# Own rows of a decoder layer in plain float32 on column tiles of 64, with the sample row's products shared between TensorE and VectorE

## The edit

From the gates on, a tile is one block of 128 rows by all 1024 columns. Nothing is split there: for each tile TensorE makes two plain float32 products of the 64 own prompt rows, one for each half of the columns, on two column tiles of 64, so that a result is [128 x 512] with the left half of the columns on partitions 0 to 63 and the right half on 64 to 127. The sample row is left out of these. Its products for one half of the tiles are made by VectorE (weights x scalar of the partition, summed over tiles in `sample_sums`); for the other half TensorE makes, per pair of tiles, four products on column tiles of 32, and folds VectorE's sums in by two products with ones. The sample's result is copied by ACT (`zs`) and turned into columns by four small products (`gz`), and everything that follows for the sample works on [128 x 8]. Own rows now work on [128 x 512] in DVE and ACT. The weight ring gets two more slots (`more`) from the gates on; a slot there is free once TensorE and, where it takes part, VectorE have used both tiles. The order of the branches becomes b, a, c, `out` and `up` are no longer cut into interleaved halves, and the root of the mean square comes from products with constants. Earlier stages keep their form.

```diff
+for _kind, _blocks, _chunks in (("g0", KC, 1), ("g1", KC, 1), ("g2", KC, 1), ("b", 4, 1), ("a", 4, 1), ("c", 2, 1), ("out", KC, 1), ("up", KC, DFF // D), ("down", FF, 1)):
+    for _n in range(_chunks):
+        cut(_kind, _n, _blocks, D)
 NT = len(TILES)
 NPAIR = NT // 2
-RING, HIGHS = 6, 5
+RING, MORE, HIGHS = 6, 2, 5
...
+def by_tensor(u):
+
+    kind, _, kc, _, _ = TILES[u]
+    return kind in FLAT and (kind == "c" or kc % KC >= (2 if kind in ("a", "b") else 4))
...
+SLOT, REUSES = [], []
+for _n in range(NPAIR):
+    REUSES.append(_n - RING if _n < FLAT_AT else _n - RING - MORE)
+    SLOT.append(RING + _n - FLAT_AT if FLAT_AT <= _n < FLAT_AT + MORE else _n % RING if _n < RING else SLOT[REUSES[_n]])
+SLOT_USE = [sum(SLOT[m] == SLOT[n] for m in range(n)) for n in range(NPAIR)]
...
+        xo = place("xo", [P, KC, OWN])
...
+            def sample_terms(u):
+
+                kind, n, kc, _, _ = TILES[u]
+                k = FLATS.index((kind, n))
+                total, x_ = sample_sums[k % 2], sample_input(kind, kc)
+                await_raw(dve, u)
+                await_sample_input(dve, kind, n, kc)
+                if FIRST[kind, n] == u:
+                    if k < 2:
+                        dve.wait_ge(v_out, 16)
+                        await_taken(dve, "so3")
+                    else:
+                        dve.wait_ge(group_done, GROUP_COUNT[LAST[FLATS[k - 2]]])
+                    nc.vector.tensor_scalar(total[:], raw(u), x_, None, ALU.mult).then_inc(sample_used, 1)
+                else:
+                    dve.wait_ge(sample_used, SAMPLE_COUNT[u] - 1)
+                    stt(total[:], raw(u), x_, total[:], ALU.mult, ALU.add).then_inc(sample_used, 1)
...
-            def whole(kind, kc):
-
-                if kind == "up":
-                    return hg[:, kc - 4, :]
-                if kind in ("a", "b"):
-                    return {"a": convy, "b": osb}[kind][:, kc, :]
-                if kind == "down":
-                    return hidw[:, 4 * WHOLE_HIDDEN.index(kc // 4) + kc % 4, :]
-                return {"out": mixw}.get(kind, xw)[:, kc - WHOLE[0], 0:W]
...
-                src, at = {"c": (bins, 8), "a": (bins, 0), "b": (bins, 4), "out": (mixs, 0), "up": (hgs, 0),
-                           "down": (hids, 0)}.get(kind, (xm, 0))
...
+            def project_flat(u):
+
+                kind, _, kc, _, _ = TILES[u]
+                chunk = chunk_of(u)
+                await_raw(pe, u)
+                if u == FIRST[chunk]:
+                    if kind == "g0":
+                        pe.wait_ge(xo_made, 1)
+                    elif kind == "b":
+                        await_taken(pe, "so3")
+                        await_taken(pe, "dred")
+                    elif kind == "a":
+                        pe.wait_ge(cb_made, 2)
+                    elif kind == "c":
+                        await_taken(pe, "lo")
+                    elif kind in ("out", "up"):
+                        await_taken(pe, {"out": "tm", "up": "th"}[kind])
+                if kind == "down" and kc % KC == 0:
+                    await_taken(pe, f"tu{kc // KC}")
+                out = bank_of(u)
+                for e in range(2):
+                    ins = mm(out[rows_of(e), :], own_rows(kind, kc), raw(u)[:, COLS * e:COLS * e + COLS], u == FIRST[chunk], u == LAST[chunk],
+                             tile_position=(0, HD * e))
+                ins.then_inc(tile_done, 1)
+                if u in GROUPS[chunk]:
+                    sample_group(u, chunk)
...
+            def sample_group(u, chunk):
+
+                kind, n = chunk
+                groups, k = GROUPS[chunk], FLATS.index(chunk)
+                opens, folds = u == groups[0], u == groups[-1] and kind != "c"
+                out = open_bank(pe, f"zs{k}") if opens else bank["Z0"]
+                if folds:
+                    pe.wait_ge(sample_used, SAMPLE_COUNT[u])
+                    for e in range(2):
+                        mm(out[32 * e:32 * e + 32, :], ones[:, 0:32], sample_sums[k % 2][:, COLS * e:COLS * e + COLS], opens, False,
+                           tile_position=(0, 32 * e))
+                for i in range(2):
+                    kc = TILES[u - 1 + i][2]
+                    await_sample_input(pe, kind, n, kc)
+                    x_ = sample_input(kind, kc).to_broadcast([P, 32])
+                    for e in range(2):
+                        row = 64 * i + 32 * e
+                        ins = mm(out[row:row + 32, :], x_, raw(u - 1 + i)[:, COLS * e:COLS * e + COLS], opens and not (folds and i == 0),
+                                 u == groups[-1], tile_position=(0, row))
+                ins.then_inc(group_done, 1)
...
+            def sample_columns(k):
+
+                await_taken(pe, f"zs{k}")
+                out = open_bank(pe, f"gz{k}")
+                for j in range(4):
+                    ins = mm(out[:, 2 * j:2 * j + 2], sample_row[:, P * j:P * j + P], half, True, True)
+                ins.then_inc(full(f"gz{k}"), 1)
...
+                before, landed = REUSES[n], w_in[SLOT[n]]
+                if before >= 0 and SLOT[n] == SLOT[before]:
+                    sp.wait_ge(tile_done, 2 * before + 2)
+                    if before >= FLAT_AT:
+                        if by_tensor(2 * before):
+                            sp.wait_ge(group_done, GROUP_COUNT[2 * before + 1])
+                        else:
+                            sp.wait_ge(sample_used, SAMPLE_COUNT[2 * before + 1])
+                elif n >= FLAT_AT:
...
-            def hidden_low(n):
-                if n in WHOLE_HIDDEN:
-                    return
-                dve.wait_ge(hid_hi, sum(m not in WHOLE_HIDDEN for m in range(n + 1)))
-                part = hids[:, hidden_at(n):hidden_at(n) + 4]
-                tt(part[:, :, 1, :], usq[:, n % 2], part[:, :, 0, :].bitcast(F32), ALU.subtract).then_inc(hid_lo, 1)
...
+            sample_row_out(len(FLATS) - 1)
+            await_taken(act, ("down", 0))
+            nc.scalar.activation(square[:], h[:], ACT.Square, accum_out=ystat[:, 0:1]).then_inc(ysq_made, 1)
+            await_taken(act, f"gz{len(FLATS) - 1}")
+            act.wait_ge(ysq_made, 1)
+            nc.scalar.activation(square[:, 0:KC], h_s[:], ACT.Square, accum_out=ystat[:, 1:2]).then_inc(ysq_made, 1)
+            rough_root(ystat, "ss1", yroot_made)
...
-                project(u)
+                if TILES[u][0] in FLAT:
+                    project_flat(u)
+                else:
+                    project(u)
                 run(PLAN[u])
+            run(PLAN[NT])
```

More of the change, by code:

```diff
@@ L65, in cut @@
         TILES.append((kind, chunk, k, per, width))
+FLAT = ("g0", "g1", "g2", "b", "a", "c", "out", "up", "down")
 for _kind in ("sk", "sq"):
@@ L71 @@
 REST = NG * GH * HD - COLS
-for _kind, _own in (("sv", [("dq", 0, COLS, k) for k in range(0, KC, 2)]),
-                    ("dk", [("dq", 1, REST, 0), ("dq", 1, REST, 4), ("dk", 1, REST, 0), ("dk", 1, REST, 4)]),
-                    ("dv", [("dv", 1, REST, 0), ("dv", 1, REST, 4)])):
+for _kind, _own in (
+        ("sv", [("dq", 0, COLS, k) for k in range(0, KC, 2)]),
+        ("dk", [("dq", 1, REST, 0), ("dq", 1, REST, 4), ("dk", 1, REST, 0), ("dk", 1, REST, 4)]),
+        ("dv", [("dv", 1, REST, 0), ("dv", 1, REST, 4)])):
     for _i, _k in enumerate(range(0, KC, 2)):
@@ L113, with is_whole @@
 WHOLE = (7,)
-WHOLE_HIDDEN = (7,)
 HALVED = 2
-def is_whole(kind, kc):
-    if kind == "down":
-        return kc // 4 in WHOLE_HIDDEN
-    return kind in ("a", "b") and kc in (2, 3) or kind not in ("a", "b", "c") and kc in WHOLE
+def is_whole(kc):
+    return kc in WHOLE
 def split_columns(u):
     kind, n, k0, k, width = TILES[u]
+    if kind in FLAT:
+        return 0
     if (kind, n) in KV_USES:
         return KC * P
-    return width * sum(not is_whole(kind, k0 + i) for i in range(k))
-def hidden_at(n):
-    return 4 * sum(m not in WHOLE_HIDDEN for m in range(n))
+    return width * sum(not is_whole(k0 + i) for i in range(k))
 def columns_of(kind, n):
@@ L141, in columns_of @@
         return P * n, P
-    if kind == "down" and n:
-        return COLS // 2 * (n + 1), COLS // 2
+    if kind in FLAT:
+        return D * n, D
     return COLS * n, COLS
@@ L167 @@
 SPLIT_COUNT = {u: sum(v <= u for v in SPLIT_TILES) for u in range(NT)}
+SPLIT_AT = {u: s for s, u in enumerate(SPLIT_TILES)}
+FLATS = [chunk for chunk in FIRST if chunk[0] in FLAT]
+FLAT_AT = FIRST["g0", 0] // 2
+def by_tensor(u):
+    kind, _, kc, _, _ = TILES[u]
+    return kind in FLAT and (kind == "c" or kc % KC >= (2 if kind in ("a", "b") else 4))
+SAMPLE_COUNT = {u: sum(TILES[v][0] in FLAT and not by_tensor(v) for v in range(u + 1)) for u in range(NT)}
+GROUP_COUNT = {u: sum(by_tensor(v) for v in range(u + 1)) // 2 for u in range(NT)}
+GROUPS = {chunk: [u for u in range(FIRST[chunk] + 1, LAST[chunk] + 1, 2) if by_tensor(u)] for chunk in FLATS}
+SLOT, REUSES = [], []
[3 more added lines that the diff above has]
```

(92 more changed lines are left out.)

463 lines of the change are left out of this document (220 added, 243 removed).

## The program it belongs to

```python
def rmsnorm(x, g):
    xf = x.astype(jnp.float32)
    xf = xf * lax.rsqrt(jnp.mean(xf * xf, axis=-1, keepdims=True) + RMS_EPS)
    return (xf * g.astype(jnp.float32)).astype(x.dtype)

def in_projection(h, norm_g, w_in, b_gate):
    xn = rmsnorm(h, norm_g)
    parts = jnp.split(xn @ w_in, SPLIT_POINTS, axis=-1)
    gates = tuple(jax.nn.sigmoid(parts[9 + i] + b_gate[i]) for i in range(N_BRANCH))   # 3 x [1024 x 1024]
    return parts[0:3], parts[3:6], parts[6:9], gates

# y_a = conv branch @ [512 x 1024], y_b = stick-breaking attention @ [512 x 1024],
# y_c = dilated attention @ [256 x 1024]

def merge_and_mlp(h, gates, y_a, y_b, y_c, w_out, norm_mlp_g, w_up, w_down):
    mixed = gates[0] * y_a + gates[1] * y_b + gates[2] * y_c
    h = h + mixed @ w_out                                     # [1024 x 1024]
    hn = rmsnorm(h, norm_mlp_g)
    return h + jnp.square(jax.nn.relu(hn @ w_up)) @ w_down    # [1024 x 4096], [4096 x 1024]

y_prompt = rmsnorm(h_p, norm_final_g)
y_sample = rmsnorm(h_s, norm_final_g)
```

## The kernel as it stood

| | before |
|---|---|
| time, median of 3 (lowest to highest) | 349.31 us (348.62 to 365.17) |
| time of the profiled execution, slowest core's span | 348.07 us, 346.3 us |
| spans of the 8 cores | 341.2 to 346.3 us |
| TensorE busy | 332.8 us, 96% |
| VectorE busy | 250.6 us, 72% |
| ScalarE busy | 201.2 us, 58% |
| low part of a tile on VectorE (128x1024), mean of 140 | 1138 ns |
| high part of a tile on ScalarE (128x1024), mean of 140 | 983 ns |
| plain float32 product of 512 columns in `up`, mean of 16 | 591 ns |
| moved by DMA, mean rate | 98.11 MB, 283 GB/s |

### Profiler output for the unedited kernel

How to read it: one execution, slowest core, us unless ns; L and a number is a source line. 1 busy time by engine, 2 the same in 40 slices (tenths; PEclk the granted TensorE clock), 3 DMA queues, 4 the chain that set the end, 5 groups by cost and what they waited for, 6 DMA issues and landing times.

```text
span 346.3 us, 5155 instructions; the slowest of 8 cores (341.2 to 346.3 us)
## 1 busy us (share of the span) xinstructions
PE 332.8 (96%) x1954; PEld 238.2 (69%) x1954; DVE 250.6 (72%) x331; ACT 201.2 (58%) x303; POOL 64.5 (19%) x78
## 2 busy tenths in 40 slices
PE   6899999999999999999999999998999999999993
PEld 6677777677888888899755655454455555656982
DVE  0689893468859662576869886898788888857672
ACT  3779543455474452465159765654687677646451
POOL 3018601447310273133910000000000000000000
PEclk9899999999999999999899999999999999999997
DMA  7999898688999789999999999999999999999931
GB/s 204 323 332 328 268 235 285 198 226 239 261 237 265 208 271 247 220 252 244 323 349 316 283 344 329 327 331 330 358 339 343 343 338 351 331 336 332 299 156 33
DMA packets 18366, 98.11 MB, mean 283 GB/s; under 512 B 2955, under 2 KB 3287, under 8 KB 9237
## 3 DMA queue, kind: packets, MB, share of 16 engines
q1 hardware_dynamic: 13973, 83.38, 74.3%
q0 software_dynamic: 3776, 13.89, 15.7%
q10 hardware_dynamic: 592, 0.51, 0.6%
HBM read 96.82 MB, written 6.44 MB: 298 GB/s over the span
## 4 chain that ended last, share of the span: by engine, by line
PE 70%; DMA 11%; DVE 10%; ACT 5%; issue 4%; DVEq 0%; ACTq 0%
PE bankM L1384 39%; PE bankB L1384 24%; DMA ring<-in_w_dram 11%; DVE rlow L1036 5%; PE bankR L1384 3%; PE bankZ L1384 3%; ACT whi L718 2%; PE bankB L1387 1%; DVE mix L1036 1%; PE bankR L1387 1%; DVE mtmp L1039 1%; DVE h L1036 1%; DVE sample_sum_of L1039 0%; DVE pw L1271 0%; ACT lg L883 0%
## 5 line engine op out<-in xcount | busy, mean ns | idle before, releaser
L1036 DVE TENSOR_TENSOR rlow<-ring,whi 128x1024 fp32r<-128x1024 f32 (+3 forms) x140 | 155.3, 1138 | 41.1 <-ACT whi L718 40.1
L718 ACT ACTIVATE whi<-ring 128x1024 fp32r<-128x1024 f32 (+3 forms) x140 | 134.1, 983 | 54.8 <-DMA ring<-in_w_dram 34.5
L1384 PE MATMUL bankM<-whi,xm 128*66 128x512 f32 (+1 forms) x154 | 49.2, 383 | 0.0
L1384 PE MATMUL bankM<-whi,hgs 128*66 128x512 f32 x112 | 40.1, 416 | 0.9 <-DVE hgs L1036 0.9
L1384 PE MATMUL bankM<-whi,hids 128*66 128x256 f32 (+1 forms) x168 | 39.4, 325 | 0.6 <-DVE rlow L1036 0.6
L1384 PEld LDWEIGHTS bankM<-whi,xm 128*66 128x66 f32 x154 | 20.9, 138 | 13.5 <-issue 3.3
L619 POOL DMA_INDIRECT kv<-in_kpool_dram,offs x16 | 21.6, 1348 | 45.3 <-DVE offs L1122 21.5
L1384 PE MATMUL bankB<-xsh,whi 128*128 128x512 f32 (+1 forms) x64 | 25.4, 397 | 3.6 <-DVE xsl L1039 3.5
L1384 PE MATMUL bankM<-rlow,xm 128*66 128x512 f32 (+1 forms) x77 | 28.0, 364 | 0.0
L1384 PE MATMUL bankM<-rlow,hids 128*66 128x256 f32 (+1 forms) x84 | 26.7, 318 | 0.0
L1384 PEld LDWEIGHTS bankM<-whi,hids 128*66 128x66 f32 x168 | 21.9, 136 | 6.9 <-DVE rlow L1036 1.4
(11 more groups left out here) (271 smaller groups left out, 536.0 us busy)
## 6 DMA issues: line engine op xcount, KB each, us to landing
ring<-in_w_dram SPq DMA_DIRECT2D x71, 1024.0 KB, 9.8
ring<-in_w_dram SPq DMA_DIRECT2D x6, 512.0 KB, 11.4
xr<-in_x_dram SPq DMA_DIRECT2D x8, 257.0 KB, 9.7
out_win_k_dram<-in_win_k_dram POOLq DMA_DIRECT2D x3, 534.0 KB, 9.9
out_win_v_dram<-in_win_v_dram POOLq DMA_DIRECT2D x3, 534.0 KB, 11.0
brow<-in_bgate_dram SPq DMA_DIRECT2D x3, 264.0 KB
bias<-in_bias_dram SPq DMA_DIRECT2D x1, 704.0 KB, 17.3
out_win_k_dram<-in_win_k_dram POOLq DMA_DIRECT2D x1, 445.0 KB, 10.1
```

The lines of the kernel that those rows point to most:

```text
L718: return nc.scalar.activation(out, in_, ACT.Copy, **kw)
L1036: return nc.vector.tensor_tensor(out, a, b, op)
L1384: return nc.tensor.matmul(out, lhsT, rhs, start=start, stop=stop, **kw)
```

## On the chip

The edit cost 1.8% of the run time.

The changed kernel is slower: by the runs taken side by side with the kernel before, its time is 1.018 times that of the kernel before (95% interval 1.0145 to 1.0215), which is about 6 us on 349. The profiled execution took 354.37 us (before 348.07 us), its slowest core's span is 352.6 us (before 346.3 us), and the spans of the cores lie between 344.4 and 352.6 us (before 341.2 and 346.3 us). In some executions several cores have a lower clock, whatever the kernel; their times are left out here, so that the last three experiments have only one or two times each and no interval, and the traces of the fourth and the sixth experiment come from such executions, in which cores 2 to 5 and cores 0 to 5 were untouched.

A forecast was written before the change was run, and what follows sets the result against it. The prediction took weight transfers, 1.55 us a tile, to set the pace from the gates on, with a compute chain at the end. 349.3 - 4 (end) - 3 (bandwidth) gave 342.5 us, rounded; range 335 to 349.5.

The forecast's parts named there:

- a shorter end: After the last weights land: smaller TensorE backlog, less about 1.5 us for the sample row, a gain of about 4 us.
- more bandwidth: Over 155 us of weight transfers: one to two per cent more from fewer writes and steadier slots, 3 us gained.
- does little: At 60 to 100 us, DMA share 0.83: little effect, since the two new slots open only behind keys and values.
- strongest way to the other side: Changed stages: serial column tiles, idle TensorE, clock 1.2 GHz, tile over 1.6 us; 8 us growth, 357 us; slower by over 2%: 0.07.
- Two plain products took 1.02 us together: Profile row, one alone 0.59 us: read as the second plain product starting 0.43 us after the first.
- 1.3 us a tile even without overlap: Tiles from the gates on: 2 x 0.43 plus on average one sample product of 0.43, under the transfer's 1.55 us.
- VectorE's price: Tiles from the gates on: VectorE (DVE) has about 1.14 us of work for every second tile.
- The backlog at the end: TensorE's work after the last weights land at about 333 us: shrinks from 7.60 to about 2 us.
- 1.5 forecast: At the end: the sample row adds about 1.5 us of copy, turn and sum.
- off the path: From the gates to the down projection: transfers set the pace, so nearly all freed compute saves no time.

The follow-up runs named there:

- the last three experiments: Kernel before, own keys on second query chunk's bank: 357.4 us; changed kernel, wait filled with 13 products: 351.58, 351.83 us; two banks, 1 MB loads moved back: 350.12 us.
- the fourth: Kernel before, with the own dilated keys put on the PSUM bank of the second query chunk: one time, 357.4 us.
- the sixth experiment: Changed kernel with second query chunk and own values on bank X0, and gate bias and own rows loaded later, with the attention bias: one time, 350.12 us.

## Afterwards

### Why the prediction was wrong

It forecast 342.5 us, a gain of 7: 4 from a shorter end and 3 from more bandwidth, and nothing from the stages ahead of the gates. The changed kernel is 1.8% slower, 6 us.

**The main cause lies ahead of the changed stages, and was not looked at.** The prediction had the change act from about 170 us on and put the earlier part at nothing, as one where it "does little". But the change takes one of the two PSUM banks on which own-row chunks alternated, to use it from the gates on. The own dilated keys then need the bank of the second query chunk, which VectorE, busy with other work, reads only at 102.5 us (before, at 102.2 us, with the other bank free for the keys): TensorE waits 2.8 us on every core. Its granted clock then falls from 1.00 to 0.50 on seven of eight cores; on the slowest one it averages 0.55 and 0.60 over the next 8 us, 0.45 x 4 + 0.40 x 4 = 3.4 us of lost TensorE time. With the second bank used in that stage too, and all else of the change kept, the time is that of the kernel before (ratio 1.0004, interval 0.9978 to 1.003). With the keys put on the bank of these queries in the kernel before, and nothing else changed, its one time is 1.9% longer (357.4 us against 350.5 to 350.9 us).

The prediction's strongest way to the other side had single banks, an idle TensorE and a clock at half in it, and a loss of 8 us. It placed them between the chunks of the changed stages, where the time with both banks in use shows no loss on the whole, and gave them a small chance. So the mechanism was known; where it would strike was not looked for.

**The low clock was the larger part.** With the wait filled by products that nobody reads, the clock stayed at 1.00 and the changed kernel took 351.6 and 351.8 us against 350.5 to 350.9 us of the kernel before: 0.3% in place of 1.8%, by two times. Across cores the same is seen. With the bank shared in the kernel before, the core whose clock stayed up lost 2.7 us between the read and the convolution, and three others with the same wait and a clock at half behind it 5.7 to 6.7 us. The Trainium skill, in "TensorE: Matmul & The Clock Gate", section "HAM oscillation — how this bites in real kernels", has this mechanism for waits for data: an idle array is throttled to half and the work behind the wait starts cold. In kind the trace agrees, here with a wait for a PSUM bank; a wait of 2.8 us was enough on seven cores and not on the eighth.

**A second wait came with the new place of two loads.** The gate bias and the own rows (1 MB) are now loaded while the last pages of values are gathered. TensorE waited for these pages on seven cores, 2.6 us on the slowest, and on four cores the clock fell again; there the stretch up to the convolution lost 11 to 13 us in all, about half by this wait and its clock. With both banks in use and these loads moved back the wait was 1.0 us or less and the clock stayed up on all cores. Whether that shortens the whole was not settled by its one time, 350.12 us against 350.5 to 350.9 us: the convolution came earlier, and the stages behind it, with a DMA share of 1.00, took longer (202 to 204 us to the end, where it had been 195 to 200). With the second wait left in and the first removed there was no loss in time against the kernel before, so the second alone does not make the changed kernel slower.

**"Two plain products took 1.02 us together" was misread.** That row with x2 is one plain product, written as two records: before, a chunk of `up` had one plain product, eight in all, and the rows count sixteen (so do the "16" of the table of the profile before). A plain product of 512 columns thus holds TensorE 0.86 us, two records 0.43 us apart, not 0.43 us. It starts at 262.08 us, and behind it come:

```profile
262.54 0.79 PE L1384 MATMUL bankM<-whi,hgs 128*66 128x512 f32 x1
263.17 0.40 PE L1384 MATMUL bankM<-rlow,hgs 128*66 128x512 f32 x1
```

From 262.08 to 263.17 us TensorE makes this product and one split product, and split products start 0.23 us apart: 1.09 - 0.23 = 0.86 us. The sum "1.3 us a tile even without overlap" would have been 2.6 us, over the 1.55 us of the transfer. The Trainium skill, in "FP8 and Floating Point Precision", section "TensorE Precision Notes", says that true float32 makes four passes through the array; at 2.4 GHz that is an estimate of 0.85 us for 512 columns, and the trace agrees. What saved the step is luck: the prediction did not count on an overlap of the column tiles, and they do overlap: two products on tiles of 64 take 0.88 us together, four on tiles of 32 take 0.99 us. A tile of `down` came out at 1.14 us. In `up`, with the sample's turn (1.05 us a chunk), the folds and the turns of the hidden rows, it came out at 47.1 / 32 = 1.47 us, close to the transfer's pace. VectorE's price was low as well: its multiply and add of a tile took 1.28 us, not 1.14.

**The backlog at the end did not shrink.** Forecast were 2 us in place of 7.6. Measured: last weights at about 337 us, last product done at 344.62 us, 7.6 us. With the two banks in use early it was still about 6.4 us (332.7 to 339.1). Why is argued, not shown, as no run changed the number of slots or the order of the halves: the gates, the branches and `out` no longer interleave their halves, between them the sample's row is copied and turned and own rows are turned, and TensorE reaches `up` late while transfers fill eight slots instead of six, so that the last weights can land further ahead of their use. What stays known is that the term of 4 us was not there.

**The end got longer by 2.1 us, against 1.5 forecast:** 8.0 us from the last product to the end, before 5.9 us. Right in kind, and nearly in size.

**No bandwidth was gained.** The prediction added 3 us for one to two per cent more bandwidth. At 215 to 255 us the transfers ran at 325 GB/s with a share of 0.98, before at 338 GB/s with 1.00. Fewer writes of ScalarE and VectorE beside them did not speed them up, and no row of the kernel before had spoken for it.

**Right was** only that most of the compute taken from VectorE (250.6 to 192.5 us busy) and ScalarE (201.2 to 111.4 us) was off the path: with the early loss taken out the kernel is no faster than before. By the middle of the eight cores the changed kernel needs 4 us more from the first convolution result to `up`, and 9 us less from there to the end. But without the 4 us of the end and the 3 us of bandwidth that left no gain, and with the early wait it left a loss.

### What to carry to other kernels

When a change takes a PSUM bank (or any buffer) from a ring, list every earlier user of that ring and ask when its reader comes; the cost may stand far from the lines that were meant. Count a wait of TensorE with the clock behind it, and look at all cores: the same wait of 2.8 us cost 2.7 us on a core whose clock stayed up and 5.7 to 6.7 us on cores where it fell. Before taking a duration from a row, divide its count by the number of products in the code.

### What was not expected of the hardware

- After the same wait of 2.8 us the granted clock fell to 0.50 on seven cores and stayed at 1.00 on one; with 2.8 us of work added some us ahead of that wait, it fell on three cores and stayed up on five.
- A plain float32 product of 512 columns is two records, 0.22 us apart each when two column tiles of 64 run side by side (24 records in 5.30 us): two products cost 0.88 us, what one costs alone (0.86 us).
- VectorE's multiply and add of 128 x 1024 float32 with a scalar per partition took 1284 ns on the mean. The plain subtraction of that size took 1226 ns in the kernel before (mean of 107); the 1138 ns of the table is a mean over 140 that also has smaller tiles in it.
